# Hybrid mLSTM and conv backbone: projections of the next head between the products of a head's scan, adaLN products in column strips, reciprocal roots on GpSimd

## What was changed

The mixer works head by head. Only the three projection stages of head 0 come ahead of the scan; while a head's first pass is on its way, TensorE makes the next head's q and k, and beside its second pass the next head's v and o. All projections use one PSUM bank, each after the eviction of the one before it. Buffers for q, k and v hold two heads. The convolution, tanh and evictions of the next head stand between the steps of the scan in the queues of DVE and ACT. The weights are laid out in the new order.

An adaLN stage becomes one 128-row block of the weights by 2048 columns. The stationary operand is the two conditions, padded to 32 columns; the weights are the moving operand, four strips of 512 columns that go to four strips of 32 partitions in one PSUM bank, accumulated over eight stages. ACT copies the bank, four small products turn it back, and DVE adds the bias. Of the 48 stages 8 still come first, 24 lie in the mixer (one in each of the first 14 passes, five in each of the last two) and 16 beside the conv module.

The Newton root is replaced by an addition and a power of -0.5 on GpSimd. The buffers in HBM are cleared one store a pass instead of at the start. The denominator takes two DVE operations fewer by pass, and the gate rows of the conv module are made later.

```diff
-ADA_STAGES = 2 * 6 * D // 256
-ADA_FIRST = 8
-ST_IN = ADA_FIRST
-N_IN = 24
-ST_ADA = ST_IN + N_IN
-ADA_LAST = 3 * 4
+ADA_TILES = 4
+ADA_COLS = 512
+ADA_WIDE = ADA_TILES * ADA_COLS
+ADA_STAGES = 2 * 6 * D // ADA_WIDE * KD
+ADA_FIRST = KD
+N_IN = 3 * HEADS
+ADA_LAST = 2 * KD
 ADA_MID = ADA_STAGES - ADA_FIRST - ADA_LAST
-ST_OUT = ST_ADA + ADA_MID
...
 N_PW1 = 8
+ITS = G * HEADS
+ADA_TAIL = 5
+def ada_through(it):
+    return ADA_FIRST + min(it + 1, ITS - 2) + ADA_TAIL * max(it + 3 - ITS, 0)
...
+def in_beside(it):
+    h, g = it // 2, it % 2
+    if h + 1 == HEADS:
+        return []
+    return [3 * h + 4, 3 * h + 5] if g else [3 * h + 3]
+MIXER = [("in", s) for s in range(3)]
+for _it in range(ITS):
+    MIXER += [("in", s) for s in in_beside(_it)]
+    MIXER += [("ada", a) for a in range(ada_through(_it - 1), ada_through(_it))]
+IN_STAGE = [ADA_FIRST + MIXER.index(("in", s)) for s in range(N_IN)]
+ADA_AT = {a: ADA_FIRST + MIXER.index(("ada", a)) for a in range(ADA_FIRST, ADA_FIRST + ADA_MID)}
...
             pool.memset(pad[:, :, :, :, 0:2], 0.0).then_inc(memsets, 1)
             pool.memset(pad[:, :, :, :, P + 2:P + 4], 0.0).then_inc(memsets, 1)
             pool.wait_ge(zeros_ready, 1)
-            pool.wait_ge(loaded[0], 16)
-            for i in range(ITEMS + 1):
-                pool.dma_start(xg[i * P:(i + 1) * P, :], zeros).then_inc(xg_zeroed, 16)
-            for i in range(EXPERTS + 1, ITEMS + 1):
-                pool.dma_start(yg[i * P:(i + 1) * P, :], zeros).then_inc(xg_zeroed, 16)
-            for h in range(HEADS):
-                if h >= 2:
-                    pool.wait_ge(num_done, 2 * (h - 2) + 2)
+            def state_in(h):
                 pool.dma_start(c0b[:, h % 2, :, :], c0[h]).then_inc(c0_in[h % 2], 16)
+            roots = [0]
...
+            def norm_root(q):
+                pool.wait_ge(ss_ready, q + 1)
+                pool.wait_ge(ss1_ready, q + 1)
+                pool.tensor_scalar(mean[:, :], ss[:, :], EPS, None, ALU.add).then_inc(mean_ready, 1)
+                roots[0] += 1
+                pool.wait_ge(mean_ready, roots[0])
+                pool.tensor_tensor(rstd[:, :], mean[:, :], half[:, :], ALU.pow).then_inc(rstd_ready, 1)
+            norm_root(0)
+            state_in(0)
+            state_in(1)
+            for it in range(ITS):
+                h, g = it // 2, it % 2
+                pool.wait_ge(hs_squared, it + 1)
+                pool.tensor_scalar(mean[:, 0:1], small[:, 4:5], EPS, None, ALU.add).then_inc(mean_ready, 1)
+                roots[0] += 1
+                pool.wait_ge(mean_ready, roots[0])
+                pool.tensor_tensor(small[:, 6:7], mean[:, 0:1], half[:, 0:1], ALU.pow).then_inc(hs_root, 1)
+                if g == 1 and h + 2 < HEADS:
+                    pool.wait_ge(num_done, it + 1)
+                    state_in(h + 2)
+                if it < ITEMS + 1:
+                    pool.dma_start(xg[it * P:(it + 1) * P, :], zeros).then_inc(xg_zeroed, 16)
+                elif it < ZEROED:
+                    i = it - OVER
+                    pool.dma_start(yg[i * P:(i + 1) * P, :], zeros).then_inc(xg_zeroed, 16)
+            norm_root(1)
             pool.wait_ge(x_ready, 3)
             pool.memset(pad31, 0.0).then_inc(memsets, 1)
+            norm_root(2)
+            norm_root(3)
             pool.wait_ge(xg_zeroed, 16 * ZEROED)
             pool.wait_ge(htok_ready0, 2)
...
+            def ada_evict(w, stage):
+                act.wait_ge(stage_used, stage + 1)
+                if w >= 1:
+                    act.wait_ge(ada_turned, w)
+                act.activation(ada_rows, ps[:, MODB, :], ACT.Copy).then_inc(ada_out, 1)
...
+            def qk_out(h):
+                act.wait_ge(stage_used, IN_STAGE[3 * h] + 1)
...
+                for j in range(2):
+                    ins = act.activation(pad[:, h % 2, j, :, 2:P + 2],
+                                         ps[:, MISC, j * T:(j + 1) * T].rearrange("p (g t) -> p g t", g=G), ACT.Copy)
+                ins.then_inc(proj_out, 1)
...
+            def ada_out_after(it):
+                for w in wide_done(ada_through(it - 1), ada_through(it)):
+                    ada_evict(w, ada_stage(w * KD + KD - 1))
+            qk_out(0)
+            v_out(0)
+            qk_tanh(0)
+            o_out(0)
             decay_scores(0)
-            for it in range(ITS):
-                h, g = it // 2, it % 2
-                if it + 1 < ITS:
+            for h in range(HEADS):
+                more_in = h + 1 < HEADS
+                it = 2 * h
+                act.wait_ge(num_done, it + 1)
+                if h >= 2:
+                    act.wait_ge(c_stored[h % 2], 16 * (h // 2))
+                act.activation(stc[:, h % 2, :, :], ps[:, QB:QB + 2, 0:DVA], ACT.Copy).then_inc(qc_used, 1)
+                act.wait_ge(qc_used, it + 1)
+                act.dma_start(c_out[h], stc[:, h % 2, :, :]).then_inc(c_stored[h % 2], 16)
+                head_squared(it)
+                decay_scores(it + 1)
+                if more_in:
+                    qk_out(h + 1)
+                ada_out_after(it)
+                it = 2 * h + 1
+                act.wait_ge(num_done, it + 1)
+                for d in range(DIR):
...
+                ins.then_inc(qc_used, 1)
+                if more_in:
+                    qk_tanh(h + 1)
+                head_squared(it)
+                if more_in:
+                    v_out(h + 1)
                     decay_scores(it + 1)
...
+                    o_out(h + 1)
+                ada_out_after(it)
             act.wait_ge(m_ready, 1)
             act.dma_start(m_out, small[0:ROWS, 1:2]).then_inc(m_stored, 16)
             gate_copies(0)
...
             STT, TT, TS = dve.scalar_tensor_tensor, dve.tensor_tensor, dve.tensor_scalar
-            def rsqrt(out, total, n, width, last=None):
-                v, y, t = (root[:, i, 0:width] for i in range(3))
-                bits = mybir.dt.int32
-                link(TS(v, total, 1.0 / n, EPS, ALU.mult, ALU.add))
-                link(TS(t.bitcast(bits), v.bitcast(bits), 1, None, ALU.logical_shift_right))
-                link(TS(y.bitcast(bits), t.bitcast(bits), -1.0, float(0x5F3759DF), ALU.mult, ALU.add))
-                for step in range(3):
-                    link(TT(t, y, y, ALU.mult))
-                    link(STT(t, t, -0.5, v, ALU.mult, ALU.mult))
-                    end = STT(out if step == 2 else y, t, 1.5, y, ALU.add, ALU.mult)
-                    if step < 2:
-                        link(end)
-                return end
...
+            def modulation(w):
+                dve.wait_ge(ada_turned, w + 1)
...
             def square_sum(q):
-                link(dve.tensor_tensor_reduce(out=xn[:, 1, :], in0=x[:, 1, :], in1=x[:, 1, :], scale=1.0, scalar=0.0,
-                                              op0=ALU.mult, op1=ALU.add, accum_out=ss[:, 1:2]))
-                dve.wait_ge(ss_ready, q + 1)
-                rsqrt(rstd[:, :], ss[:, :], D, G).then_inc(rstd_ready, 1)
+                dve.tensor_tensor_reduce(out=xn[:, 1, :], in0=x[:, 1, :], in1=x[:, 1, :], scale=1.0 / D, scalar=0.0,
+                                         op0=ALU.mult, op1=ALU.add, accum_out=ss[:, 1:2]).then_inc(ss1_ready, 1)
                 dve.wait_ge(rstd_ready, q + 1)
...
-                dve.wait_ge(hs_squared, it + 1)
-                link(rsqrt(small[:, 6:7], small[:, 4:5], DV, 1))
+            def head_normed(it):
+                dve.wait_ge(hs_root, it + 1)
...
+            conv_qk(0)
+            silu_qk(0)
+            gate_columns()
+            o_gate(0)
+            masked(0)
+            weighted_keys(0)
+            weighted(0)
+            for h in range(HEADS):
+                more_in = h + 1 < HEADS
+                it = 2 * h
+                if h >= 1:
+                    out_gate(it - 1)
+                head_sum(it)
+                masked(it + 1)
+                weighted(it + 1)
+                head_normed(it)
+                if more_in:
+                    conv_qk(h + 1)
+                out_gate(it)
+                if h >= 1:
+                    modulations(it - 1)
+                it = 2 * h + 1
+                if more_in:
+                    silu_qk(h + 1)
+                head_sum(it)
+                if more_in:
+                    masked(it + 1)
+                    weighted_keys(it + 1)
+                    weighted(it + 1)
+                    head_normed(it)
+                    o_gate(h + 1)
+                else:
+                    head_normed(it)
+                modulations(it - 1)
             out_gate(ITS - 1)
...
+            modulations(ITS - 1)
...
@@ -1113,20 +1238,31 @@
             def ada(a, n):
                 w = arrived(n)
-                hv = a // 2
-                if a % 2 == 0 and hv >= 2:
-                    pe.wait_ge(mod_ready, hv - 1)
-                    if hv == ADA_FIRST // 2 + 1:
-                        pe.wait_ge(cols_ready, 1)
-                for j in range(2):
```

(175 more changed lines are left out.)

240 lines of the change are left out of this document (91 added, 149 removed).

## The program it belongs to

```python
def trunk(x, cond, ...):                      # two groups of 128 tokens, D_MODEL 1024, DEPTH 2
    silu_c = jax.nn.silu(cond)
    for i in range(DEPTH):
        mod = (silu_c @ w_ada[i] + b_ada[i]).reshape(cond.shape[0], 6, D_MODEL)
        sh1, sc1, g1, sh2, sc2, g2 = [mod[:, s, None, :] for s in range(6)]
        h = rmsnorm(x, norm_mix[i]) * (1 + sc1) + sh1
        y = mlstm_mixer(h, ...) if i % 2 == 0 else conv_mixer(h, ...)
        x = x + g1 * y
        h = rmsnorm(x, norm_ffn[i]) * (1 + sc2) + sh2
        y = swiglu(h, ...) if i % 2 == 0 else moe_ffn(h, ...)   # moe: top 2 of 8 experts
        x = x + g2 * y
    return rmsnorm(x, norm_out), ...

def mlstm_mixer(h, w_in, w_conv, b_gate, gn_g, w_out, C0, n0, m0):
    proj = h @ w_in                            # q, k: 8 heads of 128; v, o: 8 heads of 256; gates: 32
    ...
    qk = jax.nn.silu(dwconv(qk, w_conv))       # 5 taps
    ...                                        # per head, both directions: scores with decay, state, normaliser
    hs = hf + flip(hb)
    hs = hs * lax.rsqrt(jnp.mean(hs * hs, axis=-1, keepdims=True) + EPS)
    hs = hs.transpose(0, 2, 1, 3).reshape(B, L, A_VW).astype(h.dtype) * gn_g
    out = (jax.nn.sigmoid(o) * hs) @ w_out
```

## Where the time went without the edit

| | before |
|---|---|
| median of 3 runs | 2038.84 us (2037.97 to 2042.68) |
| the profiled execution: time / span | 2043.24 / 2041.0 us |
| mean granted PE clock | 0.967 |
| busy in the span: PE, DVE, ACT, POOL | 94%, 71%, 50%, 1% |
| first / last record of the scan's numerators on v (L1221) | 222.8 / 389.7 us |
| projections (L1165, L1168) | 50.6 to 217.0 us |

### Profiler output for the unedited kernel

The page is one execution under the profiler, slowest core; times in us unless marked ns, Lnnn a source line. Parts: engine busy times, 40 slices in busy tenths (PEclk is TensorE's granted clock), DMA queues, the critical chain, the costliest instruction groups (busy, mean ns, idle before and its releaser), DMA issues.

```text
span 2041.0 us, 26805 instructions
## 1 busy us (share of the span) xinstructions
PE 1914.3 (94%) x9868; PEld 1614.7 (79%) x9868; DVE 1459.1 (71%) x1892; ACT 1026.0 (50%) x969; POOL 29.5 (1%) x52
## 2 busy tenths in 40 slices
PE   8999899997999989677999999999999999999994
PEld 7888788847999979455888888888888888888883
DVE  1710355406555569736999999999999999999995
ACT  1210111104333310116777777777777777777772
POOL 2000000000000000000000000000000000000000
PEclk9999999998999989787999999999999999999997
DMA  9644455552555345337999999999999999999982
GB/s 398 258 157 145 149 202 194 168 206 93 186 186 186 134 145 206 138 123 290 378 383 377 374 384 371 383 378 378 377 375 383 375 377 380 380 379 370 386 313 82
DMA packets 63009, 568.68 MB, mean 279 GB/s; under 512 B 7268, under 2 KB 7396, under 8 KB 15204
## 3 DMA queue, kind: packets, MB, share of 16 engines
q1 hardware_dynamic: 54144, 539.13, 69.2%
q0 software_dynamic: 5392, 19.41, 2.5%
q10 hardware_dynamic: 3412, 9.28, 1.2%
HBM read 549.43 MB, written 18.36 MB: 278 GB/s over the span
## 4 chain that ended last, share of the span: by engine, by line
PE 81%; DVE 11%; ACT 3%; issue 3%; DMA 2%; POOL 0%; SPq 0%; DVEq 0%; POOLq 0%; ACTq 0%
PE ps L1271 20%; PE ps L1273 20%; PE ps L1272 20%; PE ps L1168 5%; DVE work L973 5%; PE ps L1254 4%; PE ps L1125 3%; PE ps L1165 3%; PE ps L1400 1%; DVE w_lo L1081 1%; DMA ring<-mix 1%; PE ps L1221 1%; ACT w_hi L675 1%; PE ps L1189 1%; PE ps L1217 0%
## 5 line engine op out<-in xcount | busy, mean ns | idle before, releaser
L1081 DVE TENSOR_TENSOR w_lo<-ring,w_hi 128x1536 fp32r<-128x1536 f32 x504 | 873.3, 1755 | 77.2 <-ACT w_hi L675 76.6
L675 ACT ACTIVATE w_hi<-ring 128x1536 fp32r<-128x1536 f32 x504 | 752.1, 1494 | 231.9 <-PE ps L1273 221.7
L1271 PE MATMUL ps<-w_hi,hg 128*128 128x512 f32 x1008 | 398.0, 395 | 4.4 <-DVE w_lo L1081 4.4
L1273 PE MATMUL ps<-w_hi,hg 128*128 128x512 f32 x1008 | 394.0, 391 | 0.0
L1272 PE MATMUL ps<-w_lo,hg 128*128 128x512 f32 x1008 | 393.8, 391 | 0.0
L1271 PE MATMUL ps<-w_hi,hid 128*128 128x512 f32 x616 | 241.9, 393 | 2.9 <-DVE hid L1075 2.9
L1273 PE MATMUL ps<-w_hi,hid 128*128 128x512 f32 x616 | 240.3, 390 | 0.0
L1272 PE MATMUL ps<-w_lo,hid 128*128 128x512 f32 x616 | 240.2, 390 | 0.0
L1271 PEld LDWEIGHTS ps<-w_hi,hg 128*128 128x128 f32 x1008 | 189.9, 188 | 42.9 <-DVE w_lo L1081 4.8
L1273 PEld LDWEIGHTS ps<-w_hi,hg 128*128 128x128 f32 x1008 | 189.7, 188 | 39.9
L1272 PEld LDWEIGHTS ps<-w_lo,hg 128*128 128x128 f32 x1008 | 190.0, 189 | 38.4
(11 more groups left out here) (227 smaller groups left out, 1790.4 us busy)
## 6 DMA issues: line engine op xcount, KB each, us to landing
ring<-moe SPq DMA_DIRECT2D x252, 1536.0 KB, 8.4
ring<-mix SPq DMA_DIRECT2D x92, 1024.0 KB, 4.8
ring<-ff SPq DMA_DIRECT2D x28, 1536.0 KB, 6.4
xg<-work POOLq DMA_DIRECT2D x12, 512.0 KB, 27.4
so<-xg POOLq DMA_DIRECT2D x10, 512.0 KB, 9.0
yg<-so ACTq DMA_DIRECT2D x10, 512.0 KB, 9.3
work<-c POOLq DMA_DIRECT2D x8, 257.0 KB, 4.2
c_out<-work ACTq DMA_DIRECT2D x8, 257.0 KB, 2.7
```

Of the source, the lines that this page charges most:

```text
L675: act.activation(w_hi[:, s % W_BUFS, :], ring[:, sl, s % 2 * CUT * ROW:(s % 2 + 1) * CUT * ROW], ACT.Copy).then_inc(hi_ready, 1)
L1081: TT(w_lo[:, s % W_BUFS, :], ring[:, slot(ST_MOE + s // 2), s % 2 * CUT * ROW:(s % 2 + 1) * CUT * ROW], w_hi[:, s % W_BUFS, :].bitcast(f32 ...
L1271: pe.matmul(out, a_hi, b_hi, start=start, stop=False)
L1273: return pe.matmul(out, a_lo, b_hi, start=False, stop=stop)
```

## Timing with the edit

New time over old: 0.955, so faster.

| | before | after |
|---|---|---|
| median | 2039.51 us (2037.97 to 2042.68, 4 runs) | 1948.48 us (1946.27 to 1949.14, 4 runs) |
| ratio | | 0.955, 95% interval 0.9533 to 0.9566 |
| span of the profiled execution | 2041.0 us | 1947.4 us |
| granted PE clock | 0.967 | 0.960 |

The account below looks back on a forecast made before the run. TensorE was taken to set the pace, with projections covering the scan's chain. Mixer 62 us less (288 against 350), front about 9, later norms about 5: 76 us in sum; predicted 1960 us, range 1928 to 1992 us.

Parts of the forecast that it names:

- TensorE paces the mixer and projections cover the chain: Mixer: 167 us of projections stay and cover the scan's chain over DVE and ACT, leaving 16 passes of about 3 us.
- The strongest way to the slower side: Mixer: in-order ACT and DVE queues add 21 us projections and 25 us scan per head; about 2050 us, slower 0.03.
- 7.3 us of adaLN products: Old scan: these products stand in each pass of some 11 us, covering a chain over DVE and ACT.
- Two strips together, 1.7 us a stage: AdaLN stages: eight products of 512 columns, two strips together, take 1.7 us; 24 stages in the mixer take 41 us.
- the 288 us added up for it: Mixer: projections, passes and stages make 256 us, plus 10, 12 and 10 us; 288 against 350 us, 62 us less.
- Evictions from the one bank, 10 us: Mixer: 10 us added for evictions from the one projection bank.
- head 0, 10 us: Mixer's first head: 10 us added because it waits for gates and convolution.
- 12 us were allowed for a head without projections: Mixer's last head: 12 us added because it has no projections beside it.
- The front, 9 us: Ahead of the projections: eight first adaLN stages, limited by their loads, and the moved zeroing give about 9 us.
- Shorter roots in later norms, 5 us: Three later norms: shorter roots give about 5 us.

## Afterwards

### Why the prediction was right in the sum and wrong in some of its terms

The forecast was 1960 us; the sum behind it, 76 us off 2039, gives 1963. It rested on an adaLN stage of 1.7 us and on projections that cover the chain of a head's scan. Measured were 91 us less, a ratio of 0.955 (0.9533 to 0.9566).

**The main cause.** The mixer, from the first projection to the out-projection, went from 352.6 to 269.4 us, 83.2 us less, because two parts of the change need each other. In the old order TensorE's adaLN products were themselves what filled the wait for a head's chain over DVE and ACT. In the new order the next head's projections fill it, so that most of what is taken from the adaLN products then counts (45.8 us of the 58 that the stages alone would give). The runs show both halves:

- With the new order but strips that go one after another (3.43 us a stage) the mixer took 315.2 us and the kernel 2000.67, a ratio of 0.9803 to the kernel before: about 40 of the 91 us.
- With the strips alone in the old order the mixer took 370.7 us and the kernel 2061.14, a ratio of 1.0093: 19 us slower. TensorE waited 73.3 us for DVE in 15 of the 16 passes, and the products behind these waits ran at half pace.
- With products that nothing reads put into those waits the strips in the old order took 2040.3 us, a ratio of 1.0001. The lost pace was the slowdown; with most of it back the strips still gain little there, 2.9 us in the mixer (a head at full pace took 20.5 us against 22.0).

Together the two parts give 91 us. With Newton roots put back on DVE the mixer was no longer than with the change (266.9 us), so the roots have no share in it. The later clearing has about 4 us in the front (below); the other small parts of the new order weren't tried alone.

**TensorE paces the mixer and projections cover the chain: right.** After the change TensorE waits once, 3.6 us, between 100 and 290 us, and a head takes 29.1 us (121.81 to 150.91 between numerators of its second passes): three projections of 7.0 us, two adaLN stages of 1.0 us, and some 6 us of scan products. The strongest way to the slower side, in which convolution, evictions and scan stand in a row on DVE and ACT and a head takes 46 us, did not come about: DVE had 10.57 us of work in a window of 20 us in which TensorE was full. One reading behind it was off without bearing on the sum: 7.3 us of adaLN products do not stand in each pass of the old scan, as four of the 16 have one stage, 3.8 us.

**Two strips together, 1.7 us a stage: too careful.** The stage took 1.00 us, four strips together. Over 24 stages that is 17 us, nearly all of the 18.6 us by which the mixer came out shorter than the 288 us added up for it. In the whole sum the front, which was to give 9 us and gave nothing, goes the other way. That the forecast value lies within 11.5 us of the time is in part the luck of these two.

**Evictions from the one bank, 10 us, and head 0, 10 us: the wrong places.** The evictions cost 2.6 us of TensorE's waits (1.8 and 0.8 us, both in head 0). With 1.1 us for the copy of the gates and 1.8 us for DVE the waits of head 0 are 5.5 us in all, and from the last head's adaLN products on, where 12 us were allowed for a head without projections, they are 5.3 us to the out-projection. What stood in the mixer instead was not in the forecast: in the fifth head TensorE waits 3.6 us for DVE, whose queue has the convolution of the next head (3.63 us from 209.29) ahead of the adaLN bias that TensorE's next numerators need. These then take 2.05 us instead of 1.03, at a granted clock of 0.83 in that window. That head and the one behind it took 33.7 and 31.9 us instead of 29.1, 7.4 us in all.

**The front, 9 us: wrong, it gave nothing.** The reason given was that the first eight adaLN stages would be limited by their loads alone, and that these would come sooner without the clearing. The transposes came 6.6 us sooner, the first projection did not (50.7 against 50.6 us). Two effects of about 4 us cancel. Moving the clearing did help: with the strips but the clearing still at the start, in the two runs in the old order, the eighth stage began at 34.92 and 35.08 us instead of 30.89, and the first projection at 54.5 and 54.8 us. (What else differs between these kernels comes later, but for a wait of 1.1 us for the copy of the gates in the new order.) But the strips, against the old stages with the same clearing, took as much, for two reasons. First, the adaLN results now go through a copy, a turn and the bias (32.8 to 37.0 us). Second, TensorE waits for loads between stages and works at half pace: 1.93 us for the eight records that take 1.06 later, and 9.6 us for gate products that took 7.1 before. The loads set the start even so: the DMA engines were full either way, 418 against 421 GB/s from 20 to 40 us. With products that nothing reads in those gaps the gate products took 7.1 us again and the first projection came at 48.8 us. With Newton roots put back and no such products it came at 49.0 us (gate products 8.8 us), one run each, so how much of the loss is pace stays open.

**Shorter roots in later norms, 5 us: right.** From the out-projection to the end three executions with roots on GpSimd took 1627.3 to 1629.7 us, and three with Newton roots and otherwise the same stages 1634.9 to 1635.3 us: 5.2 to 8.0 us for four norms, that of the output among them, and none of it in the mixer. Behind the mixer 10.5 us were gained; a further 2.1 us of it is in the conv module's second products (27.1 us from first to last record against 29.2), which had begun at half pace after an idle TensorE.

### What to carry to other kernels

Ask of every piece of work that is to be made cheaper what it covers now: filler under a dependent chain was worth nothing here when it got shorter (2061.14 us against 2041.76), until something else filled the wait, so price the pair and not each part. Where a chain passes through TensorE, idle time cost twice here, in the wait and in the pace of the next products; move work there, or as a test put products there that nothing reads. Read a small term from several executions: the same stretch behind the mixer took 1627.3 to 1629.7 us, and the first projection came at 50.7 us and, with no more than the roots put back, at 49.0 us. Small stationary operands (here two conditions) are worth turning round: weights as the moving operand in four column strips ran 3.4 times as fast as one strip after another.

### What the runs showed of the hardware that was not expected

Work that nothing reads made a kernel faster. In the old order with strips, nine such products in each of 16 passes took it from 2061.14 to 2040.3 us (17.7 us less when each is taken against the kernel before as measured beside it), as four numerators fell from 1.99 to 1.14 us and the granted clock of a window rose from 0.76 to 1.00. The slow products ran at half the pace of the fast ones, which is the lower of the two levels, 1.2 against 2.4 GHz, and TensorE had idled 4.46 us just ahead of them. The Trainium skill, page "TensorE: Matmul & The Clock Gate", section "What's actually happening", has these two levels for an idle and a busy array; the records agree, 1.99 us against 1.03.

The granted clock of the windows doesn't always show it: in the changed kernel's first 20 us it reads 1.00, while each adaLN stage takes 1.93 us instead of 1.06. There the lengths of the records are the better sign.

A root by an addition and a power on GpSimd took 0.22 and 0.57 us for a column of 128, against 2.3 us for the twelve DVE operations. In the mixer this bought nothing, as the step was hidden either way.
